# A hybrid decoder block on eight cores: whole first weight chunk, tables and bias rows on other DMA queues, squares folded as they arrive

**Trace summary.** The page is one execution under the profiler, slowest core; times in us unless marked ns, Lnnn a source line. Parts: engine busy times, 40 slices in busy tenths (PEclk is TensorE's granted clock), DMA queues, the critical chain, the costliest instruction groups (busy, mean ns, idle before and its releaser), DMA issues.

```text
span 240.5 us, 4212 instructions; the slowest of 8 cores (233.0 to 240.5 us)
## 1 busy us (share of the span) xinstructions
PE 224.9 (93%) x1687; PEld 208.0 (86%) x1687; DVE 113.6 (47%) x296; ACT 83.0 (35%) x177; POOL 4.4 (2%) x14
## 2 busy tenths in 40 slices
PE   6679799949999999999999999999999999999990
PEld 6449787749978999999999999999999999999980
DVE  1292450086541002322431748276374763995962
ACT  3230431503812311000100934436074371783643
POOL 1001010010000000000001000000000000000000
PEclk9799999988999999999999999999999999999999
DMA  5989656999999998899899588998898988950002
GB/s 99 214 219 323 262 214 167 246 402 323 319 322 349 338 320 308 311 281 299 250 322 379 180 292 285 343 302 335 255 346 338 322 330 253 405 218 4 0 0 87
DMA packets 11423, 63.49 MB, mean 264 GB/s; under 512 B 1243, under 2 KB 2700, under 8 KB 4364
## 3 DMA queue, kind: packets, MB, share of 16 engines
q1 hardware_dynamic: 11404, 63.23, 79.8%
HBM read 62.30 MB, written 0.92 MB: 263 GB/s over the span
## 4 chain that ended last, share of the span: by engine, by line
issue 46%; PE 31%; DMA 16%; SPq 2%; DVE 2%; POOL 0%; ACT 0%; POOLq 0%
PE ps L872 28%; DMA band_rows<-rrow 9%; DMA raw<-in_weights 4%; DMA xt<-in_x 3%; DVE ssq L594 2%; PE aux L957 1%; PE aux L949 1%; SPq L398 1%; SPq L400 1%; PE ps L970 1%; SPq L376 1%; SPq L381 0%; DVE outbuf L834 0%; POOL r_col L428 0%; ACT sq L454 0%
## 5 line engine op out<-in xcount | busy, mean ns | idle before, releaser
L872 PE MATMUL ps<-h,raw 128*128 128x130 f32 (+1 forms) x1120 | 136.4, 282 | 7.8 <-DMA raw<-in_weights 7.8
L872 PEld LDWEIGHTS ps<-h,raw 128*128 128x128 f32 x1120 | 132.1, 193 | 11.9 <-DMA raw<-in_weights 5.3
L448 ACT ACTIVATE w_hi<-raw 128x1024 fp32r<-128x1024 f32 x26 | 27.1, 1051 | 41.0 <-DMA raw<-in_weights 36.2
L581 DVE TENSOR_TENSOR w_lo<-raw,w_hi 128x1024 fp32r<-128x1024 f32 x26 | 31.5, 1219 | 2.6 <-ACT w_hi L448 2.6
L791 DVE SCALAR_TENSOR_TENSOR conv<-ups,par,conv 128x128 f32<-128x128 f32 x88 | 24.9, 344 | 0.0
L805 DVE TENSOR_TENSOR conv<-conv 128x128 f32<-128x128 f32 x22 | 6.3, 287 | 33.7 <-ACT conv L545 33.6
L539 ACT ACTIVATE conv<-ups,par 128x128 f32<-128x128 f32 x44 | 19.2, 483 | 2.9 <-DVE ups L779 2.9
L852 PE MATMUL aux<-w_hi,f_lo 128*128 128x512 f32 x44 | 18.2, 413 | 0.0
L854 PE MATMUL aux<-w_hi,f_hi 128*128 128x512 f32 x44 | 17.4, 395 | 0.0
L853 PE MATMUL aux<-w_lo,f_hi 128*128 128x512 f32 x44 | 17.3, 394 | 0.0
L872 PE MATMUL ps<-mrg,raw 128*128 128x130 f32 x128 | 14.5, 274 | 0.0
(11 more groups left out here) (132 smaller groups left out, 165.5 us busy)
## 6 DMA issues: line engine op xcount, KB each, us to landing
raw<-in_weights SPq DMA_DIRECT2D x55, 1024.0 KB, 8.0
xt<-in_x SPq DMA_DIRECT2D x4, 258.0 KB, 7.2
band<-band_rows SPq DMA_DIRECT2D x4, 256.0 KB
raw<-in_weights SPq DMA_DIRECT2D x2, 256.0 KB, 6.9
raw<-in_weights SPq DMA_DIRECT2D x1, 512.0 KB, 7.5
gfin<-in_g_final SPq DMA_DIRECT2D x1, 512.0 KB, 9.3
out_dram<-outbuf SPq DMA_DIRECT2D x2, 256.0 KB, 2.2
band_rows<-rrow SPq DMA_DIRECT2D x1, 384.0 KB
```

Source lines behind the costliest of these rows:

```text
L448: act.activation(w_hi[:, i % RING, :], raw_of(SPLIT[i]), ACT.Copy).then_inc(s_hi, 1)
L581: dve.tensor_tensor(w_lo[:, i % RING, :], raw_of(SPLIT[i]), w_hi[:, i % RING, :].bitcast(F32), ALU.subtract).then_inc(s_lo, 1)
L872: mm = pe.matmul(dst, w_tile(u, at0 + k), acts[:, k, cols], start=k == 0, stop=k == kn - 1)
```

**Timings so far.**

| | us |
|---|---|
| time before, median of 3 runs (lowest to highest) | 263.08 (262.39 to 263.25) |
| span of the profiled execution, slowest core (all cores) | 240.5 (233.0 to 240.5) |
| TensorE busy | 224.9 (93%) |
| VectorE busy | 113.6 (47%) |
| ScalarE busy | 83.0 (35%) |
| GpSimd busy | 4.4 (2%) |
| DMA, mean over the span | 264 GB/s, 63.49 MB |
| TensorE waiting for weight chunks, three times in all | 7.8 |

**Computes.**

```python
h = rmsnorm(x, g_mix)
pu, pv, q, k, v, gate_a, gate_b = split(h @ w_in)      # 512, 512, 512, 128, 128, 1024, 1024 columns
y_a = gelu(pu) * (tril(w_s) @ rmsnorm(gelu(pv), g_sgu) + b_s)       # in chunks of 128 positions
y_b = swa_sink_attention(q, k, v, sinks, rel_bias)      # window 128, 8 heads, 2 kv heads, T5 buckets
merged = sigmoid(gate_a) * (y_a @ w_pa) + sigmoid(gate_b) * (y_b @ w_pb)
x = x + merged @ w_out
gate, val = split(causal_conv3(rmsnorm(x, g_ffn) @ w_up))
x = x + (silu(gate) * val) @ w_down
out = rmsnorm(x, g_final)                               # x is (1, 1024, 1024) float32
```

**Modification.** Chunk 0 (the units k and v) is loaded by one DMA behind the first part of x, in place of two halves of k and, later, v; TensorE waits for the whole chunk before the k tile. The parameters, the bias table and the bucket rows are issued by ScalarE ahead of its squares, and the three gMLP tables behind them. The store of the bias rows, the four loads of the band and the four of its halo rows are issued by GpSimd, so that SyncE issues chunks 1 to 6 and on without a wait on the store. VectorE adds each part of the squares of x to the first as it arrives, and the reduction over eight rows becomes one addition. The lo half of the first split unit is made ahead of the first output of q.

```diff
@@ -233,7 +233,6 @@
         s_raw = [sem(f"raw_loaded{i}") for i in range(RAW)]
         s_hi = sem("unit_hi_made")
         s_lo = sem("unit_lo_made")
-        s_raw_k = [sem("k_weights_loaded0"), sem("k_weights_loaded1")]
         s_unit = sem("unit_multiplied")
         s_par = sem("params_loaded")
         s_x = [sem(f"x_loaded{i}") for i in range(XPARTS)]
@@ -252,6 +251,7 @@
         s_hlo = sem("h_lo_made")
         s_sq = sem("x_squared")
         s_ssq = sem("x_squares_added")
+        s_fold = sem("x_squares_folded")
         s_sum = sem("x_squares_summed")
         s_ms = sem("mean_square_ready")
         s_rc = sem("rsqrt1_ready")
@@ -375,30 +375,8 @@
                 ks = slice(i * XK, (i + 1) * XK)
                 sp.dma_start(xt[:, ks, :], x[:, ks, :]).then_inc(s_x[i], 16)
                 if i == 0:
-                    sp.dma_start(par[:, :], params).then_inc(s_par, 16)
-                if i % 2 == 0:
-                    cols = slice(i * XK * P, (i + 2) * XK * P)
-                    sp.dma_start(raw[:, 0, U_K, cols], weights[0][:, U_K, cols]).then_inc(s_raw_k[i // 2], 16)
-            sp.dma_start(rb[0:NBUCKET, :], rel_bias).then_inc(s_rb, 16)
-            sp.dma_start(brow[0:NBUCKET + 1, :], bucket_rows).then_inc(s_rb, 16)
-            sp.dma_start(raw[:, 0, U_V, :], weights[0][:, U_V, :]).then_inc(s_raw[0], 16)
-            for c in range(1, 5):
-                load(c)
-            sp.dma_start(gs_bc[:, :], bcast(g_sgu, [AW])).then_inc(s_gmlp, 16)
-            sp.dma_start(bs_bc[:, :, :], bcast(b_s, [KA, TOK])).then_inc(s_gmlp, 16)
-            sp.dma_start(wsT[:, :, :], w_s).then_inc(s_gmlp, 16)
-
-            sp.wait_ge(s_rrow, 1)
-            sp.dma_start(scratch.rearrange("i h c -> h i c"),
-                         rrow[0:NH, :].rearrange("h (o c) -> h o c", o=1).to_broadcast([NH, QUARTER, RC + 1])
-                         ).then_inc(s_bout, 16)
-            load(5)
-            sp.wait_ge(s_bout, 16)
-            for p0 in range(0, P, QUARTER):
-                sp.dma_start(band[p0:p0 + QUARTER, :, :], band_src(p0)).then_inc(s_band, 16)
-            for h in range(G):
-                sp.dma_start(band_h[h * HALO:(h + 1) * HALO, :, :], halo_src(h)).then_inc(s_band, 16)
-            for c in range(6, U_F // 2 + 4):
+                    load(0)
+            for c in range(1, U_F // 2 + 4):
                 load(c)
             sp.wait_ge(s_mg, KD // 2)
             sp.dma_start(gfin[:, :], bcast(g_final, [D])).then_inc(s_gfin, 16)
@@ -427,8 +405,19 @@
                 pool.wait_ge(ready, count)
                 pool.tensor_tensor(dst, src, mhalf[:, 0:1].broadcast_to([P, n]), ALU.pow).then_inc(done, 1)
 
+            pool.wait_ge(s_rrow, 1)
+            pool.dma_start(scratch.rearrange("i h c -> h i c"),
+                           rrow[0:NH, :].rearrange("h (o c) -> h o c", o=1).to_broadcast([NH, QUARTER, RC + 1])
+                           ).then_inc(s_bout, 16)
+
             pool.wait_ge(s_const, 5)
             rsqrt(r1_col[:, :], ms1[:, :], 3, s_ms, 1, s_rc)
+
+            pool.wait_ge(s_bout, 16)
+            for p0 in range(0, P, QUARTER):
+                pool.dma_start(band[p0:p0 + QUARTER, :, :], band_src(p0)).then_inc(s_band, 16)
+            for h in range(G):
+                pool.dma_start(band_h[h * HALO:(h + 1) * HALO, :, :], halo_src(h)).then_inc(s_band, 16)
 
             pool.wait_ge(s_gmlp, 48)
             pool.affine_select(out=wsT[:, :, :], in_=wsT[:, :, :], compare_op=ALU.is_ge, fill=0.0, base=0,
@@ -448,10 +437,16 @@
                     act.activation(w_hi[:, i % RING, :], raw_of(SPLIT[i]), ACT.Copy).then_inc(s_hi, 1)
 
 
+            act.dma_start(par[:, :], params).then_inc(s_par, 16)
+            act.dma_start(rb[0:NBUCKET, :], rel_bias).then_inc(s_rb, 16)
+            act.dma_start(brow[0:NBUCKET + 1, :], bucket_rows).then_inc(s_rb, 16)
             for i in range(XPARTS):
                 ks = slice(i * XK, (i + 1) * XK)
                 act.wait_ge(s_x[i], 16)
                 act.activation(sq[:, ks, :], xt[:, ks, :], ACT.Square).then_inc(s_sq, 1)
+            act.dma_start(gs_bc[:, :], bcast(g_sgu, [AW])).then_inc(s_gmlp, 16)
+            act.dma_start(bs_bc[:, :, :], bcast(b_s, [KA, TOK])).then_inc(s_gmlp, 16)
+            act.dma_start(wsT[:, :, :], w_s).then_inc(s_gmlp, 16)
             for half in range(2):
                 ks = slice(half * KD // 2, (half + 1) * KD // 2)
                 act.wait_ge(s_h, (half + 1) * KD // 2)
@@ -585,13 +580,19 @@
             dve.memset(ms2[:, 1:2], 1.0)
             dve.wait_ge(s_par, 16)
             dve.tensor_scalar(nsink[:, :], par[:, C_SINK:C_SINK + NS], -1.0, None, ALU.mult)
-            for k in range(KD):
-                if k % XK == 0:
-                    dve.wait_ge(s_x[k // XK], 16)
-                dve.tensor_scalar(h[:, k, :], xt[:, k, :], par[:, C_GMIX + k:C_GMIX + k + 1], None,
-                                  ALU.mult).then_inc(s_h, 1)
-            dve.wait_ge(s_sq, XPARTS)
-            dve.tensor_reduce(ssq1[:, :], sq[:, :, :].rearrange("p k n -> p n k"), AX_X, ALU.add).then_inc(s_ssq, 1)
+            for i in range(XPARTS):
+                dve.wait_ge(s_x[i], 16)
+                for k in range(i * XK, (i + 1) * XK):
+                    dve.tensor_scalar(h[:, k, :], xt[:, k, :], par[:, C_GMIX + k:C_GMIX + k + 1], None,
+                                      ALU.mult).then_inc(s_h, 1)
+                if i:
+                    dve.wait_ge(s_sq, i + 1)
+                    if i > 1:
+                        dve.wait_ge(s_fold, i - 1)
+                    dve.tensor_tensor(sq[:, 0:XK, :], sq[:, 0:XK, :], sq[:, i * XK:(i + 1) * XK, :],
+                                      ALU.add).then_inc(s_fold, 1)
+            dve.wait_ge(s_fold, XPARTS - 1)
+            dve.tensor_tensor(ssq1[:, :], sq[:, 0, :], sq[:, 1, :], ALU.add).then_inc(s_ssq, 1)
             dve.wait_ge(s_bm, 1)
             dve.tensor_copy(rrow[0:NH, 0:RC], aux[0:NH, BIAS, 0:RC])
             dve.memset(rrow[0:NH, RC:RC + 1], 0.0).then_inc(s_rrow, 1)
@@ -623,8 +624,9 @@
                 dve.tensor_copy(q_halo[:, 2 * j * HALO:2 * (j + 1) * HALO].rearrange("p (h t) -> p h t", h=2),
                                 q_sb[:, 2 * j:2 * j + 2, 0:HALO]).then_inc(s_qh, 1)
 
+            lo(0, 1)
             q_out(0)
-            lo(0, 2)
+            lo(1, 2)
             q_out(1)
             lo(2, KA)
 
@@ -865,8 +867,6 @@
 
 
                 for k in range(kn):
-                    if u == U_K and k % (KD // 2) == 0:
-                        pe.wait_ge(s_raw_k[k // (KD // 2)], 16)
                     if ready is not None and k % step == 0:
                         pe.wait_ge(ready, k // step + 1)
                     mm = pe.matmul(dst, w_tile(u, at0 + k), acts[:, k, cols], start=k == 0, stop=k == kn - 1)
@@ -887,6 +887,7 @@
             for _ in range(WARMUP):
                 pe.matmul(aux[:, VT, 0:P], ones[:, :], ones[:, :], start=True, stop=True)
 
+            landed(pe, U_K)
             tile(U_K, ps[:, slot("k"), 0:EXT], h, slice(0, EXT), ready=s_h).then_inc(s_unit, 1)
 
             pe.wait_ge(s_rb, 32)
```

**Estimate beforehand.** TensorE was taken to set the end, running nearly without a gap from 51.16 us. A gain of 5.1 us less a price of 1.7 us gave 3.4 us, to 259.7 us, range 257.2 to 263.3.

**Effect.** New time over old: 1.032, so slower.

The changed kernel took 271.31 us (median of 4 runs, 269.58 to 272.52) against 263.16 us before (262.39 to 264.36): a ratio of 1.032, 95% interval 1.028 to 1.036. All four runs of the changed kernel had a mean granted clock of 0.85 to 0.89 on every core, and its profile shows where: on the slowest core 0.83 from 95 to 135 us and 0.82 from 200 to 250 us, where the profile before has 1.00. Measured again on another chip, with the cores at 0.94 or more, the kernel before took 240.64 us (239.34 to 243.93) and the changed one 249.33, 249.93 and 251.09 us, a ratio of 1.040 (1.029 to 1.051).

What follows compares the result with a forecast made beforehand.

Steps and rivals of the forecast that it cites:

- the band of biases would land before the scores: Ahead of VectorE's softmax: the band should land before the scores, so the softmax doesn't become the new limit; no time counted.
- The wait for the late chunk and the slow clock behind it go away (5.1 us): TensorE from 51.16 us: the chunk comes some 5 us sooner, removing a 3.36 us wait and 1.7 us of slow clock.
- The store was slow because it stood behind the weight chunks: SyncE's queue: the bias-row store, issued at 16.58, took 22.12 us behind weight chunks, so the late chunk was issued at 42.13.
- The whole first chunk shortens the wait ahead of the v tile: Early TensorE: loading the first chunk whole should shorten the 1.71 us wait ahead of the v tile; no gain summed.
- The price of the tables and the store, 1.7 us: At TensorE's chunk wait at 29.93 us: 1.15 MB beside early chunks costs up to 3.5 us, about half given back.
- The folded squares give nothing more: VectorE's folded squares of x come before a wait on data, so they add nothing to the gain.
- The other side: Small rows on three queues slow early chunks by 6 us and more, delaying dual products: 264.5 us; chance of slower 0.17.

**Why the prediction was wrong.**

**The main cause.** The prediction was 259.7 us, a gain of 3.4 us; the kernel lost 8.2 us. The step that failed was that the band of biases would land before the scores, so that VectorE's softmax wouldn't become the new limit: the sum had nothing for it. The band landed long after them. In the changed kernel VectorE could start on it at 56.86 us, before at 47.82 us. The reason is contention: once SyncE no longer waits for the store, it keeps weight chunks in flight, and the eight small-row loads of the band, on GpSimd's queue beside them, take 16.86 us from the last issue to landing, where they took 5.7 us before (issued by 42.08 us, used at 47.82 us). With nobody waiting for the band the same transfers give 238.61 us, 11.3 us less than the changed kernel on the same chip. On another chip, where the kernel before took 242.11 us, the changed kernel with the chunks from the seventh on held back until the band had landed took 240.04 to 242.67 us, and its band 4.57 us from the last issue; with the store and the band put back on SyncE's queue the kernel took 239.04 us. The old order on one queue had been a reservation: the band's loads went out with the queue nearly empty, and the next chunks were issued behind them.

The step didn't hold even in the kernel before. There the scores were done at 43.28 us and the band was used at 47.82 us; on the other seven cores it was 0.8 to 5.2 us behind the scores too. Rows of TensorE, then of VectorE, in the profile before:

```profile
41.28 2.00 PE L940 MATMUL aux<-k_sb,q_sb 64*128 64x256 f32 x16
```

```profile
47.82 0.75 DVE L632 TENSOR_SCALAR band<-band,par 128x1024 f32<-128x1024 f32 x1 [14.21 <-DMA band_h<-band_rows]
...
53.84 0.42 DVE L680 TENSOR_TENSOR u_t<-ps,r 128x260 f32<-128x260 f32 x1
```

On this core it cost nothing, because VectorE had emptied the accumulator (`u_t`) at 54.26 us and TensorE came for it only at 60.03 us. That slack of 5.8 us was what the change could use up, and the prediction didn't read it.

**How the lateness became time.** In the changed kernel TensorE was ready for the spatial products (`w_s` times `gv`) at 58.18 us, 3.9 us after the 54.26 us at which `u_t` was scaled before. So 3.9 of the 9.04 us by which the band came later are hidden; the other 5.1 us are the wait, measured as 5.18 us. A second wait of 1.03 us followed, again for VectorE, whose unrelated scalings of `gv` and `u_t` stand behind the softmax. TensorE's granted clock was 0.50 from 65 to 70 us (the 1.2 GHz level) after it had stood: the spatial products took 3.9 us in place of 1.8 us and the next 32 matmuls 5.88 us in place of 3.84 us. Together that is 10.4 us lost. With the 5.0 us saved at the late chunk and 3.05 us lost ahead of the first pu units (both below), 8.5 of the 8.67 us are accounted for by which the row of gate matmuls behind the attention starts later.

**The wait for the late chunk and the slow clock behind it go away (5.1 us).** Right in mechanism: the 3.36 us wait is gone, the 64 matmuls take 7.41 us in place of 9.04 us, and the dry stretch of the DMA engines is filled. Its worth for the whole kernel wasn't measured alone. Net of its price the gain was forecast at 3.4 us; with nobody waiting for the band it was 2.0 us (240.64 to 238.61 us, in a kernel that leaves two small additions out as well), and with the store and the band put back on SyncE's queue 3.1 us (242.11 to 239.04 us). So the size was about right, but the way to it was not the move of the store and the band: in the kernel with both put back the wait for the late chunk was gone as well (0.20 us on one core of eight). The wait was read from the slowest core. In the profile before, four cores had it (1.78 to 3.36 us; spans of 236.8 to 240.5 us) and four had not (233.0 to 235.2 us). This row of core 0 of the kernel before shows one of the latter from 30 to 60 us (columns: stretch, length, busy us of PE, PEld, DVE, ACT and POOL, granted clock, DMA share, GB/s), with TensorE busy for 29.94 of 30 us at full clock:

```profile
30.00:60.00 30.00, 29.94 (x212) 26.39 (x210) 13.99 (x30) 10.28 (x28) 2.04 (x2) 1.00 0.97 299
```

What ends on the slowest cores can be gained only down to the others.

**The store was slow because it stood behind the weight chunks.** This reading holds in part. With only the store and the band moved to GpSimd's queue, the store took 11.3 to 12.1 us on the eight cores, on SyncE's queue in the kernel before 15.3 to 22.1 us on the six where the chain shows it. In the changed kernel, where the tables are in flight too, it took 12.2 to 16.5 us.

**The whole first chunk shortens the wait ahead of the v tile.** The wait of 1.71 us went, but TensorE's tile of v (its product of x and the v weights) did not come sooner: 18.23 us in place of 15.88 us, since the k tile ahead of it had to wait for the whole chunk and for later parts of x. Over the eight cores the v tile starts at 15.41 to 18.23 us (median 16.5 us) in place of 13.51 to 16.99 us (15.3 us). TensorE's timeline on the slowest core of the changed kernel:

```profile
8.75 3.81 PE L872 MATMUL ps<-h,raw 128*128 128x258 f32 x8 [3.79 <-DMA raw<-in_weights]
...
13.12 3.81 PE L872 MATMUL ps<-h,raw 128*128 128x258 f32 x8 [0.57 <-DVE h L586]
```

Eight matmuls take 3.81 us here at a granted clock of 0.50 (12 to 18 us), after TensorE had stood 3.79 us and again 0.57 us; sixteen took 3.75 us for the v tile before, at full clock. That is this core; at 12 to 18 us others had a mean of 0.68 to 1.00.

**The price of the tables and the store, 1.7 us.** The prediction let them slow the early chunks. The size was of the right order, the place was not. The first pu units start 3.05 us later than before on the slowest core (46.25 against 43.20 us); over the eight cores the median is 41.2 us before, 43.6 us after and 43.0 us when measured again on another chip, so 1.9 to 2.5 us. A chunk did come later: ScalarE began its second pair of splits at 33.29 us after waiting 2.38 us for it, before at 29.66 us. But from the v tile to the spatial products TensorE waits on no core of the changed kernel, and its split products begin at 32.44 us without a wait. What came late was TensorE itself, out of the slow k and v tiles.

**The folded squares give nothing more.** Not tested alone. They are in the kernel of 239.04 us, together with the whole chunk, the moved tables and the reordered split. What the record shows of its gain of 1.4% is that the store landed 3.75 us sooner there and the wait for the late chunk was gone; which of the parts did that stays open.

**The other side.** The way to a slower kernel that the prediction named, early chunks slowed by 6 us and more, did not come about: the split products start 2.5 us later than before (32.44 against 29.93 us) and wait for no chunk. The contention was named with the right partners and the wrong victim: past the v tile TensorE waited for no weights at all, while the few bytes of the band came 9 us later.

**How the queues share.** In the profile of the changed kernel on the second chip, from 15 to 60 us, the DMA queues show (packets, MB, share of the 16 engines' time):

```profile
q1 hardware_dynamic: 1635, 11.91, 82.0%
q0 software_dynamic: 640, 1.45, 10.7%
q10 hardware_dynamic: 432, 0.79, 7.4%
```

GpSimd's queue, q0, held the store and the band, and got 10.7% of the engines' time beside 82.0% for the weights on q1; q10 is ScalarE's, with the tables. The Trainium skill, "DMA: Bandwidth & Descriptors", section "Queues, rings and completion order", states that each engine goes round its queues packet by packet. The shares would fit a queue of small packets that waits its turn behind larger ones (1.45 MB in 640 packets against 11.91 MB in 1635 is 2.3 KB against 7.3 KB each); no run here shows the order of the packets itself, so how the contention comes about is argued, and that it does is measured.

**What to carry to other kernels.**

Before a wait is taken out of a DMA queue, ask what it kept out of the way: here it reserved the DMA engines for a small load with a deadline, and freeing the queue gave them to weights that nobody needed yet. Price every small load on a queue of its own by how long it takes beside the stream, and look at what stands behind its consumer in program order. Before "it will land in time" goes into a sum at nothing, read from the trace when it lands now and when it is needed, and so how much it may slip. When a wait is read from the slowest core, read the same stretch on the others before the gain is put into the sum.

**What the runs showed of the hardware that was not expected.**

The same eight loads, issued by GpSimd within 4.6 us, landed 4.57 us after the last issue with no weight chunk behind them, and 16.86 and 17.90 us after it with the stream running. Issued from ScalarE's queue beside the stream they took 22.76 us, so GpSimd's queue as such did not make them slow. While the DMA engines had little but the band to move, their share was 0.89 at 182 GB/s (36 to 42 us, chunks held back), against 0.98 at 311 GB/s in the same stretch of the changed kernel on the second chip: for each busy microsecond these short rows moved about two thirds of what the mix with the stream did.
